# The windowed group of a dilated attention: query halves against near key blocks on quarters of the array, 640 key columns for 768

## The diff under test

Keys and values of group 0 keep the order of the tokens. A round's 128 queries of residue r are tokens r, r+4, ...; the first 64 of them lie in tokens 0 to 255, the last 64 in tokens 256 to 511. The first half is scored against token blocks 0, 1 and 2 (columns 0 to 383), the second half against blocks 1 and 2 (columns 128 to 383) and block 3, which is put into columns 0 to 127. Each of these products has 64 queries, so it covers 64 rows by 64 columns of the array. The score tile is 640 columns wide. The masks follow, the turned tile has five blocks for six, and of the value products the one of column block 0 is cut into two, of 64 query columns each. Two evacuations on VectorE, of group 0's keys and of its values, no longer reorder their columns.

```diff
@@ -92,7 +92,11 @@
     VB_OFF, C_OFF, G_OFF = UB_OFF + BW, UB_OFF + 2 * BW, UB_OFF + 3 * BW
     ATT = HEADS * RES
     PAIRS = ATT // 2
-    KEYS = S + 2 * P
+
+
+    NEAR = 3 * P
+    HQ = P // 2
+    KEYS = NEAR + 2 * P
     QK_UNITS = ((0, 1), (2, 3), (4, 5))
 
 
...
@@ -482,29 +486,36 @@
...
             for r in range(RES):
 
-                m0 = masks[:, r * KEYS:r * KEYS + S]
-                for sign, base_ in ((1, r), (-1, WINDOW0 - r)):
-                    nc.gpsimd.affine_select(out=m0, in_=m0, compare_op=ALU.is_ge, fill=MASKED, base=base_,
-                                            pattern=[[-sign, RES], [-RES * sign, P]],
-                                            channel_multiplier=RES * sign).then_inc(mask_step, 1)
+
+                near = masks[:, r * KEYS + P:r * KEYS + NEAR]
+                for sign, base_ in ((1, r - P), (-1, P + WINDOW0 - r)):
+                    nc.gpsimd.affine_select(out=near, in_=near, compare_op=ALU.is_ge, fill=MASKED, base=base_,
+                                            pattern=[[-sign, 2 * P]], channel_multiplier=RES * sign).then_inc(mask_step, 1)
                     n += 1
                     pool.wait_ge(mask_step, n)
 
-                m1 = masks[:, r * KEYS + S:r * KEYS + S + P]
+                ends = masks[:, r * KEYS:r * KEYS + P]
+                for sign, base_, fill_ in ((1, r, MASKED), (-1, WINDOW0 - r, MASKED), (-1, 3 * P - 1 - r, 0.0)):
+                    nc.gpsimd.affine_select(out=ends, in_=ends, compare_op=ALU.is_ge, fill=fill_, base=base_,
+                                            pattern=[[-sign, P]], channel_multiplier=RES * sign).then_inc(mask_step, 1)
+                    n += 1
+                    pool.wait_ge(mask_step, n)
+
+                m1 = masks[:, r * KEYS + NEAR:r * KEYS + NEAR + P]
                 nc.gpsimd.affine_select(out=m1, in_=m1, compare_op=ALU.is_ge, fill=MASKED, base=0,
                                         pattern=[[-1, P]], channel_multiplier=1).then_inc(mask_step, 1)
                 n += 1
@@ -819,12 +830,18 @@
                     if n == RES:
 
                         pe.wait_ge(evacuated[0], free + 6)
-                    for g in range(GROUPS):
-                        q, k = g * S + r * P, (GROUPS + g) * S
-                        k0, k1 = (k, k + S) if g == 0 else (k + r * P, k + (r + 1) * P)
-                        col = 0 if g == 0 else S + (g - 1) * P
+                    q, k = r * P, GROUPS * S
+
+                    for h, k0, k1, col in ((0, 0, NEAR, 0), (1, P, NEAR, P), (1, NEAR, S, 0)):
                         for b in range(2):
-                            mm = nc.tensor.matmul(outs[b][:, col:col + k1 - k0], t[rows_of(b), q:q + P], t[rows_of(b), k0:k1],
+                            nc.tensor.matmul(outs[b][h * HQ:(h + 1) * HQ, col:col + k1 - k0],
+                                             t[rows_of(b), q + h * HQ:q + (h + 1) * HQ], t[rows_of(b), k + k0:k + k1],
+                                             start=True, stop=True)
+                    for g in range(1, GROUPS):
+                        q, k = g * S + r * P, (GROUPS + g) * S + r * P
+                        col = NEAR + (g - 1) * P
+                        for b in range(2):
+                            mm = nc.tensor.matmul(outs[b][:, col:col + P], t[rows_of(b), q:q + P], t[rows_of(b), k:k + P],
                                                   start=True, stop=True)
                             if g == GROUPS - 1:
                                 mm.then_inc((side_done[0], scored_b)[b], 1)
@@ -849,13 +866,15 @@
                     pe.wait_ge(pT_made, counts["pT"].next())
                     pe.wait_ge(side_evacuated[0], counts["sv0"].now(1 if n == PAIRS - 1 else 0))
                     pe.wait_ge(head_made, counts["head"].next())
-                    for c in range(KEYS // P):
-                        g, t = (0, c) if c < TILES else (c - TILES + 1, r)
+
+                    parts = ((0, 1, P, 0, P), (0, 2, 2 * P, 0, P), (0, 0, 0, 0, HQ), (0, 3, HQ, HQ, P),
+                             (1, r, NEAR, 0, P), (2, r, NEAR + P, 0, P))
+                    for m, (g, t, c0, q0, q1) in enumerate(parts):
                         for b in range(2):
                             col = t * A_WIDTH + g * A_OUT + (2 * jp + b) * HEAD_DIM
-                            mm = nc.tensor.matmul(side[1][rows_of(b), KEYS:KEYS + P], v[:, col:col + HEAD_DIM],
-                                                  pT[b][:, c * P:(c + 1) * P], start=(c == 0), stop=(c == KEYS // P - 1))
-                            if c == KEYS // P - 1:
+                            mm = nc.tensor.matmul(side[1][rows_of(b), KEYS + q0:KEYS + q1], v[:, col:col + HEAD_DIM],
+                                                  pT[b][:, c0:c0 + q1 - q0], start=(m == 0), stop=(m == len(parts) - 1))
+                            if m == len(parts) - 1:
                                 mm.then_inc(head_done, 1)
 
                 for n in range(PAIRS):
@@ -1834,6 +1853,9 @@
                 rstd_i = rstd[:, :].rearrange("p (i r) -> p i r", r=RES)
 
                 def take_values(u):
+                    if u == 0:
+                        evac(0, scaled(two(vT[0][:, :]), 0))
+                        return
                     for c in range(2):
                         i_ = nc.vector.tensor_tensor(
                             vT[u][:, c * S:(c + 1) * S].rearrange("p (r i) -> p i r", r=RES),
@@ -1853,6 +1875,9 @@
                     take_values(u)
 
                 def take_qk(jp, chunk, s, c):
+                    if chunk == GROUPS:
+                        return nc.vector.tensor_tensor(qk[jp][:, chunk * S:(chunk + 1) * S], psum[s][:, c * S:(c + 1) * S],
+                                                       rstd[:, :], ALU.mult)
                     d_ = qk[jp][:, chunk * S:(chunk + 1) * S].rearrange("p (r i) -> p i r", r=RES)
                     s_ = psum[s][:, c * S:(c + 1) * S].rearrange("p (i r) -> p i r", r=RES)
                     return nc.vector.scalar_tensor_tensor(d_, s_, HEAD_DIM ** -0.5 if chunk < GROUPS else 1.0, rstd_i,
```

More of the change, by code:

```diff
@@ L303, in trunk @@
         TURNS_AT = (38, 76, 114, 152, 185, 217, 249, 281)
-        MASK_STEPS = 1 + P // RES + (RES - 1) + 3 * RES
+        MASK_STEPS = 1 + P // RES + (RES - 1) + 6 * RES
         OUT_DVE = ((0, 0, D // 2), (0, D // 2, D), (2, 0, D), (3, 0, D // 2))
@@ L483, in _ @@
             pool.wait_ge(consts_made, 4)
-            nc.gpsimd.memset(masks[:, S + P:KEYS], MASKED).then_inc(mask_step, 1)
+            nc.gpsimd.memset(masks[:, NEAR + P:KEYS], MASKED).then_inc(mask_step, 1)
             n = 1
             for d in range(0, P, RES):
-                m2 = masks[:, S + P:KEYS]
+                m2 = masks[:, NEAR + P:KEYS]
                 pool.wait_ge(mask_step, n)
@@ L494, in _ @@
             for r in range(1, RES):
-                nc.gpsimd.tensor_copy(masks[:, r * KEYS + S + P:(r + 1) * KEYS], masks[:, S + P:KEYS]).then_inc(mask_step, 1)
+                nc.gpsimd.tensor_copy(masks[:, r * KEYS + NEAR + P:(r + 1) * KEYS], masks[:, NEAR + P:KEYS]).then_inc(mask_step, 1)
                 n += 1
             for r in range(RES):
-                m0 = masks[:, r * KEYS:r * KEYS + S]
-                for sign, base_ in ((1, r), (-1, WINDOW0 - r)):
-                    nc.gpsimd.affine_select(out=m0, in_=m0, compare_op=ALU.is_ge, fill=MASKED, base=base_,
-                                            pattern=[[-sign, RES], [-RES * sign, P]],
-                                            channel_multiplier=RES * sign).then_inc(mask_step, 1)
+                near = masks[:, r * KEYS + P:r * KEYS + NEAR]
+                for sign, base_ in ((1, r - P), (-1, P + WINDOW0 - r)):
+                    nc.gpsimd.affine_select(out=near, in_=near, compare_op=ALU.is_ge, fill=MASKED, base=base_,
+                                            pattern=[[-sign, 2 * P]], channel_multiplier=RES * sign).then_inc(mask_step, 1)
                     n += 1
                     pool.wait_ge(mask_step, n)
-                m1 = masks[:, r * KEYS + S:r * KEYS + S + P]
+                ends = masks[:, r * KEYS:r * KEYS + P]
[5 more added lines that the diff above has]
+                m1 = masks[:, r * KEYS + NEAR:r * KEYS + NEAR + P]
                 nc.gpsimd.affine_select(out=m1, in_=m1, compare_op=ALU.is_ge, fill=MASKED, base=0,
```

## The computation

```python
A_GROUPS = ((128, 1), (512, 4), (2048, 16))      # (window, dilation)

def dilated_attention_mixture(q, k, v):
    outs, lses = [], []
    for g, (window, dil) in enumerate(A_GROUPS):
        o, lse = dilated_window_attention(q[:, :, g], k[:, :, g], v[:, :, g], window, dil)
        outs.append(o)
        lses.append(lse)
    w = jax.nn.softmax(jnp.stack(lses, axis=0), axis=0)
    o = jnp.sum(w[..., None] * jnp.stack(outs, axis=0), axis=0)
    return o.reshape(Bn, S, A_OUT)
```

## Baseline

| | before |
|---|---|
| median of the runs | 2308.83 us |
| profiled execution | 2309.07 us, span 2307.3 us |
| granted TensorE clock, mean | 0.999 |
| PE busy | 2292.3 us (99%), 13006 instructions |
| DVE busy | 1492.6 us (65%) |
| ACT busy | 838.5 us (36%) |
| POOL busy | 27.7 us (1%) |
| chain that ended last | PE 98%, DVE 1% |
| score products, L827 | 1% of the chain |
| value products, L856 | 1% of the chain |

### One profiled run, no edit

One profiled execution on the slowest core, in us unless ns is written; L12 is line 12 of the kernel. 1 busy time (PEld: TensorE's weight loads), 2 busy tenths in 40 slices (PEclk: granted clock), 3 DMA queues, 4 the chain that ended last, 5 costly groups with the idle time before them and its releaser, 6 DMA issues.

```text
span 2307.3 us, 30268 instructions
## 1 busy us (share of the span) xinstructions
PE 2292.3 (99%) x13006; PEld 1992.2 (86%) x13006; DVE 1492.6 (65%) x1646; ACT 838.5 (36%) x899; POOL 27.7 (1%) x58
## 2 busy tenths in 40 slices
PE   8999999999999999999999999999999999999998
PEld 7899898887888888999988999989878888889997
DVE  6678687555544566877766877765554445669695
ACT  5333333323522333333433333432344223324332
POOL 4000000000000000000000000000000000000000
PEclk9999999999999999999999999999999999999999
DMA  5233224322222323232323232332212233232312
GB/s 158 81 109 115 87 92 132 92 73 64 73 87 86 122 93 97 92 127 82 102 92 109 92 129 73 109 115 83 83 51 78 87 115 108 91 110 92 125 59 91
DMA packets 231387, 222.59 MB, mean 96 GB/s; under 512 B 4208, under 2 KB 229600, under 8 KB 231264
## 3 DMA queue, kind: packets, MB, share of 16 engines
q1 hardware_dynamic: 225744, 215.29, 29.6%
q10 hardware_dynamic: 5520, 5.51, 0.7%
HBM read 218.69 MB, written 2.10 MB: 96 GB/s over the span
## 4 chain that ended last, share of the span: by engine, by line
PE 98%; DVE 1%; ACT 0%; DMA 0%; issue 0%; DVEq 0%; ACTq 0%
PE psum L557 60%; PE psum L603 14%; PE side L603 10%; PE psum L809 6%; PE psum L743 2%; PE side L827 1%; PE side L856 1%; PE side L557 1%; PE psum L569 1%; PE side L843 0%; PE side L838 0%; PE side L753 0%; PE side L725 0%; DMA x_in<-in_x_dram 0%; PE side L764 0%; PE psum L696 0%
## 5 line engine op out<-in xcount | busy, mean ns | idle before, releaser
L557 PE MATMUL psum<-h_hi,w_hi 128*128 128x512 f32 x1072 | 420.5, 392 | 1.0 <-DVE w_lo L1380 0.8
L557 PE MATMUL psum<-h_hi,w_lo 128*128 128x512 f32 x1072 | 417.3, 389 | 0.0
L557 PE MATMUL psum<-h_lo,w_hi 128*128 128x512 f32 x1072 | 417.1, 389 | 0.0
L1380 DVE TENSOR_TENSOR w_lo<-raw,w_hi 128x2048 fp32r<-128x2048 f32 (+2 forms) x135 | 275.5, 2041 | 107.9 <-ACT w_hi L932 107.3
L932 ACT ACTIVATE w_hi<-raw 128x2048 fp32r<-128x2048 f32 (+2 forms) x135 | 230.7, 1709 | 293.8 <-PE psum L557 270.4
L557 PE MATMUL psum<-act_hi,w_lo 128*128 128x512 f32 x656 | 255.2, 389 | 0.0
L603 PE MATMUL psum<-s_hi,hi 128*128 128x256 f32 x896 | 253.6, 283 | 0.0
L603 PE MATMUL psum<-s_lo,hi 128*128 128x256 f32 x896 | 253.6, 283 | 0.0
L557 PE MATMUL psum<-act_hi,w_hi 128*128 128x512 f32 x640 | 248.3, 389 | 0.0
L557 PEld LDWEIGHTS psum<-h_hi,w_hi 128*128 128x128 f32 x1072 | 201.3, 188 | 44.4 <-issue 2.5
L557 PEld LDWEIGHTS psum<-h_lo,w_hi 128*128 128x128 f32 x1072 | 201.3, 188 | 42.7 <-issue 1.4
(11 more groups left out here) (257 smaller groups left out, 4167.8 us busy)
## 6 DMA issues: line engine op xcount, KB each, us to landing
raw<-in_ffn_w_up_dram SPq DMA_DIRECT2D x44, 1024.0 KB, 5.3
raw<-in_ffn_w_gate_dram SPq DMA_DIRECT2D x43, 1024.0 KB, 5.4
raw<-in_w_in_dram SPq DMA_DIRECT2D x42, 1024.0 KB, 5.3
raw<-in_ffn_w_down_dram SPq DMA_DIRECT2D x32, 1024.0 KB, 5.3
raw<-in_ffn_w_down_dram SPq DMA_DIRECT2D x16, 768.0 KB, 5.8
raw<-in_w_in_dram SPq DMA_DIRECT2D x24, 512.0 KB, 4.0
raw<-in_w_out_dram SPq DMA_DIRECT2D x8, 1024.0 KB, 5.2
raw<-in_w_proj_b_dram SPq DMA_DIRECT2D x8, 512.0 KB, 3.4
```

The costliest lines, as they stand in the source:

```text
L557: mm = nc.tensor.matmul(dst[:, c * S:(c + 1) * S], l[:, a], r[:, b], start=first and k == ks[0] and n == 0, stop=last and k == ks[-1] and ...
L1380: nc.vector.tensor_tensor(w_lo[s][:, a], raw[s][:, a], w_hi[s][:, a].bitcast(F32), ALU.subtract).then_inc(split_made, 1)
```

## Forecast, written ahead of the run

TensorE was taken to bound the kernel: turns 0.22, values 0.15 and scores 0.12 sum to 0.49 us a pair, 7.8 us for 16, so 2301.0 us, set at 2301.6 us for partial overlap; range 2298.8 to 2308.5 us.

## On the chip

About level: a run takes 0.33% less time than it did.

The changed kernel takes 2301.03 us (median of 7 runs, 2300.47 to 2301.21), the kernel before 2308.97 us (7 runs, 2308.25 to 2309.1): 7.94 us less, a ratio of 0.9967 with a 95% interval of 0.9956 to 0.9977. The profiled execution is of 2300.97 us with a span of 2299.2 us; the granted TensorE clock is 0.999 as before.

What follows compares the result with a forecast made beforehand.

Steps and rivals of the forecast that it cites:

- quarters of the array overlapped only in part: First group's scores: the possibility for which the forecast was moved from 2301.0 to 2301.6 us.
- That TensorE bounds the rounds: Head pairs: every piece of the chain of waits is TensorE, so what TensorE saves is the gain.
- VectorE's and ScalarE's shorter passes bring nothing by themselves: Mask, scale and copy passes: cut from 768 to 640 columns, they stay off the path.
- Turns, 0.22 us a round: TensorE's turns: five blocks instead of six in each of two groups, 2 x 0.11 = 0.22 us less a pair.
- Values, forecast at 0.15 us a round: Value products: 640 query columns instead of 768, 0.24 us less in proportion, taken as 0.15 us.
- The allowance of 0.09 us for the weight loads of the two half blocks: Value products: 0.15 us taken instead of 0.24, since two half blocks load as many weights as whole ones.
- That the four quarters run side by side: First group's scores: 384 columns instead of 512 in two passes, about 0.22 us less a pair.
- Halves one after the other: First group's scores: 768 columns streamed, 0.43 us more, kernel near 2311.4 us; no separate chance given.
- the second half start only with the first one's second pass: First group's scores: issue in order, about 0.1 us more, kernel near 2306 us; no separate chance given.
- Scores, forecast at 0.12 us a round: Score products: about 0.22 us less from the quarters, with 0.1 us given back, a pair.
- the 0.10 us: Scores: an estimate given back for one more change of tiling between the quarters and the next groups.

## Looking back

### Why the prediction was right in its total, and where two of its steps missed

The forecast was 2301.6 us: a sum of 7.8 us over 16 rounds of attention, which gives 2301.0 us, less a little in case the quarters of the array overlapped only in part. The main cause of the measured gain (2308.97 to 2301.03 us, 7.94 us) is less TensorE time in these rounds: a round takes 0.44 us less (13.14 to 12.70 us from one first score product to the next), and all of them together 7.2 us less (99.29 to 95.69 us in the first layer, 99.29 to 95.70 us in the second). From the first FFN run to the end the two profiled executions differ by the same 7.2 us (2268.5 to 2261.3 us). The rest lies in the first 38 us.

- **That TensorE bounds the rounds, and that VectorE's and ScalarE's shorter passes bring nothing by themselves: right.** In the rounds the chain is TensorE alone before and after, and its shorter steps make up the whole difference. Before, the second tile was ready 0.85 us before the round's turns began; after, 1.15 us.
- **Turns, 0.22 us a round: right.** Two groups of six transposes took 1.32 us, two of five take 1.10 us.
- **Values, forecast at 0.15 us a round: the direction right, the term too small.** They went from 1.46 to 1.26 us, 0.20 us, near the full sixth (0.24 us). The allowance of 0.09 us for the weight loads of the two half blocks was the mistake: with the product of block 0 left whole, 20 records took 1.24 us, against 1.26 us for 24. Here the two halves of a block cost 0.02 us more than the whole block.
- **That the four quarters run side by side: right.** They begin within 0.02 us; with the second half's score products left out, the stretch from the first quarter product to the next group took 0.79 us instead of 0.81 us. Neither rival path happened. Halves one after the other would have cost 0.43 us a round, by the prediction's own figure. Nor does the second half start only with the first one's second pass: it began 0.01 us after the first half, 0.36 us before that pass (547.19, 547.18 and 547.55 us). The Trainium skill, "TensorEngine Tiling (Array Packing)", section Key Properties, says that tiles operate independently, with weight loads and matmuls in parallel; the trace agrees, with the first weight loads of the four quarters too beginning within 0.02 us (547.17 to 547.19 us).
- **Scores, forecast at 0.12 us a round (0.22 less 0.10 for the change of tiling): the term was too large.** The 0.22 us, taken as a quarter less of the first group's two passes, is what 128 columns take in two passes of 0.11 us each, while a quarter of the 0.62 + 0.42 us that the passes have in the chain would be 0.26 us; the 0.10 us had no row behind it. The scores gave 0.06 us (1.51 to 1.45 us), because the change of tiling cost more. The quarters and their end saved 0.16 us (0.97 to 0.81 us up to the first product of group 1), not 0.22, and the four passes of groups 1 and 2 then took 0.10 us more (0.54 to 0.64 us), through a gap of 0.21 us where 0.11 us is usual. By the difference to 0.22 us, the change of tiling thus costs about 0.16 us a round, 2.6 us over 16 rounds. With the second half's products left out the gap was still there; with the whole product in place of quarters it was gone. The same section of the Trainium skill's page says that changing the tiling mode drains TensorE; the delay in the trace, 0.16 us net, fits that, but no row shows what TensorE does in it.
- **What the sum left out: the masks at the start.** The forecast for the rounds came to 7.8 us and they gave 7.2 us; that the sum still met 7.94 us is luck, as a gain at the start, which I had not named, filled the place. The forecast itself, 2301.6 us or 7.2 us less than 2308.83, equals what the rounds gave by luck too: it was lowered for quarters that overlap only in part, and they overlapped in full. Before, GpSimd's selects over 512 mask columns ran beside VectorE's additions, which feed TensorE's first FFN run, and slowed them: three additions took 4.21 us and the next 0.93 us. In the kernel before with its mask building held back, so that selects of 128 columns ran there instead, they took 3.77 and 0.69 us, 0.68 us less; in the changed kernel, with selects of 128 and 256 columns beside them, 3.75 and 0.70 us. Since the step behind them took 0.10 us more there (2.40 us for 2.30), 0.59 us of the gain go with the masks. Another 0.27 us of the profiled difference of 8.1 us lie ahead of the additions, where 12 matmuls took 4.91 us before and 4.71 us after, and the same matmuls vary as much between other executions. With the mask building held back the kernel before took 2307.81 us against 2308.8 us, and the changed one 2300.76 us against 2301.03 us; the ranges overlap in both cases, so the size rests on the rows. The Trainium skill, "GPSIMD Engine Reference", section Key points, says that GpSimd shares its SBUF interfaces with VectorE and contends with VectorE instructions that have two SBUF inputs; the additions have two, and the trace agrees for the selects of 512 columns (1.40 and 1.55 us for 1.24); beside the narrower ones the additions kept their 1.24 us.

So the words of the change name its smaller part. With group 0 scored whole in a tile of 640 columns, as many score columns as before, the kernel took 2302.07 us, 6.7 us less than the kernel before on the same chip (2308.8 us). These come from what the narrower tile spares in turns, values and the masks' building, and the quarters add 1.0 us. What stays open is why the projection's matmuls between the rounds' steps take 0.02 us a round more (67.36 to 67.51 us in the first layer); they took 67.65 us with the scores whole, so the quarters don't cause it. It also stays open why only some of the additions beside a wide select were slower, and whether narrow ones are quite free: with group 0 scored whole, one addition beside selects of 256 columns took 1.31 us.

### What to carry to other kernels

When TensorE is the whole chain, price a narrower tile by every TensorE step that passes over it: here the turns and the value products of the two heads gave 0.42 us a round, and the scores, where the idea acts, 0.06 us. Packing quarters paid here by the columns that it took off the longest quarter, less about 0.16 us a round for the change of tiling: a saving of 128 columns in two passes (0.22 us) is only a little more than that. More products in one stretch of the same tiling would share that cost; no run here tried it. Setup work on GpSimd was not free in the first microseconds, when VectorE is on the path; look at what runs beside it there.

### What the runs showed of the hardware that was not expected

- A product on its own quarter overtakes an earlier one in the program: the second half's second pass began at 547.46 us, the first half's at 547.55 us.
- Leaving a 64x64 tiling cost twice: the next product came 0.44 us after the start of a pass of 384 columns, about 0.12 us more than these columns take (0.32 us, an estimate from 0.43 us for 512), and its second pass again 0.21 us later. With the tiling of row halves throughout, passes of 128 columns start 0.11 us apart. The first pass of the quarters, ahead of it, cost less than that of row halves: the second pass came 0.37 us after it with 384 columns, 0.05 us more than they take, against 0.54 us with 512 columns, 0.11 us more.
- The start of this kernel varies by itself. Its first 12 matmuls of 512 columns took 4.91 us before and 4.71 us after, and 4.36, 4.89, 4.03, 5.01 and 3.93 us in the profiled executions of the kernels with masks held back (before, after), without the second half's score products, with group 0 scored whole, and with the value product uncut. The spacing falls from 0.43 to 0.23 us at another matmul each time, after the same eight transposes ahead of them, while the rows read a granted clock of 1.00 (2.4 GHz) in that stretch. The windows of the kernel before (columns: window, us, busy us and count of each engine, granted clock, DMA share, GB/s):

```profile
9.60:12.60 3.00, 3.00 (x7) 2.40 (x8) 3.00 (x5) 1.70 (x3) 2.45 (x9) 1.00 1.10 341
```

  and with the values uncut:

```profile
9.60:12.60 3.00, 3.00 (x10) 2.39 (x10) 3.00 (x5) 1.78 (x3) 2.45 (x9) 1.00 1.11 341
```

  Seven and ten matmuls fit into the same 3 us at the same reading. Differences of half a microsecond between two profiled executions of this kernel are therefore no evidence by themselves.
